# An HGRN2 mixer rebuilt: heads in a pipeline, finer score blocks, fewer passes

## The diff under test

The reference's computation stays. In words:

- **Order of pieces.** PE now does `hf`, `hq`, `hg`, and then `hv` inside the loop, one piece in each of its first four iterations. The transposes stand after the second and third `hq` piece. The output gate's Silu is evicted before the loop.
- **Pipeline.** The loop has 12 iterations. Iteration i holds on PE: decays of head i, the `hv` piece i (i < 4), scores of head i-1, values of head i-2, means of a finished pair (every second i). The queues of ACT and DVE have the same shifts. `e` and `ar` have two sets, for even and odd heads. Scores go to banks of the ring `proj`, no longer to the decays' banks.
- **Decays in two passes.** log_f is held as a high and a low fp32r part (ACT copies, DVE subtracts), the 0/1 matrices are rounded once to fp32r (`hg_matrix`), and each decay is a high and a low matmul, 960 columns per half. Level 1 is left to a 64 column `step`.
- **Levels.** The two multiplications per level become one of 128 x 128 over an access pattern that takes k on even and q on odd blocks (`keys_and_queries`); level 1 has one of 128 x 64. Eight instructions per half, fifteen before.
- **Wide levels in place.** Levels 32 and 64 and the half before are matmuls of just their blocks, put at their place in one bank that a matmul with zeros has cleared (`scores`); ACT copies 384 columns as `blocks` into `ar`.
- **Fine levels by predicated copies.** Diagonal and levels 1 to 16 are matmuls of 128 x 128 or with 64 moving columns; DVE puts them into `ar` with six `copy_predicated` per half, each waiting for the one before (`weights`). The mask multiplication and the sum over levels are gone.
- **Norm inside.** The head norm is cut into its steps, and a pair's steps run in the loop's iterations.

The core of the new loop:

```diff
+                for i in range(12):                                        # PE
+                    if i < 8:
+                        decays(i)
+                    if i < 4:
+                        project(("hv", i), "hgrn_in", (8 + i,), hk, ("dve_out", "hv", i), tm=True)
+                    if 1 <= i < 9:
+                        scores(i - 1)
+                    if 2 <= i < 10:
+                        values(i - 2)
+                    if i >= 4 and i % 2 == 0:
+                        head_norm_pair(("hgrn",), q.o, i // 2 - 2, 1, proj)
+                def scores(hd):
+                    e = q.e[hd % 2]
+                    bank = claim(proj, "blocks", hd)
+                    pe.e.matmul(bank.ap[:, 0:3 * P], zeros, const[:, 0:3 * P], start=True, stop=False, skip_group_check=True)
+                    for z in range(2):
+                        pe.wait_ge(*at("dve_level", hd, z))
+                        for b in (32, 64):
+                            v = q.of_level(e[z], b)
+                            for r in range(0, P, 2 * b):
+                                out = bank.ap[r:r + b, 2 * z * P + r + b:2 * z * P + r + 2 * b]
+                                pe.e.matmul(out, v[:, r:r + b], v[:, r + b:r + 2 * b], start=False, stop=False, skip_group_check=True)
+                    pe.e.matmul(bank.ap[:, P:2 * P], e[0][:, whole:whole + P], e[1][:, whole:whole + P], start=False, stop=True, ...)
+                    for z in range(2):
+                        bank = claim(proj, "score", "hgrn", hd, z)
+                        pe.e.matmul(bank.ap[:, 0:P], kt, qt)
+                        pe.e.matmul(bank.ap[:, P:P + 64], kt, e[z][:, step:step + 64])
+                        for n, b in enumerate((2, 4, 8, 16)):
+                            ...
+                def levels(hd):                                            # DVE
+                    for z in range(2):
+                        after(("act_exp", "hgrn", hd, z), ("act_out", "hq", hd // 2))
+                        for b in (32, 64, 2, 4, 8, 16):
+                            v = q.of_level(e, b).rearrange("p (g r b) -> p r g b", r=2, b=b)
+                            dve.e.tensor_tensor(v, v, q.keys_and_queries(hd, z, b), ALU.mult)...
+                def weights(hd):
+                    for z in range(2):
+                        after(("act_step", "blocks", hd), ("pe_score", "hgrn", hd, z))
+                        dve.e.copy_predicated(ar, mask[:, 0:P], bank[:, 0:P])...
+                        for n, b in enumerate((1, 2, 4, 8, 16)):
+                            after(("dve_placed", hd, z, n))
+                            dve.e.copy_predicated(q.later(ar, b), mask[...], bank[...])...
+                for i in range(12):
+                    if i < 4:
+                        piece_begins("hv", i)
+                    if i < 8:
+                        levels(i)
+                    if i < 4:
+                        ... # copy of hv piece i to q.vz
+                    if 1 <= i < 9:
+                        weights(i - 1)
+                    if i >= 4 and i % 2 == 0:
+                        head_norm_pair(("hgrn",), q.o, i // 2 - 2, 1, ...)
```

More of the change, by code:

```diff
@@ L101, in constants, with level, later @@
     first["ret_decay"] = (tab * P ** -0.5).reshape(P, -1).astype(f)
-    hg = np.zeros((P, 9, P), f)
-    mask = np.zeros((P, 8, P), f)
-    for n, b in enumerate((1, 2, 4, 8, 16, 32, 64)):
+    def level(b):
         same = u // b == t // b
[L109 to L115, removed]
+        return np.where((t // b) % 2 == 1, same & (u <= t), same & (u > t)).astype(f)
+    def later(b):
+        return ((u // (2 * b) == t // (2 * b)) & ((u // b) % 2 == 0))[:, (i // b) % 2 == 1].astype(f)
+    step = (u == t)[:, 1::2].astype(f)
+    decay = [[level(2), level(4), level(8), level(16)]] + [[level(32), level(64), whole.astype(f), step] for whole in (u > t, u <= t)]
+    third = {"hg_decay": np.concatenate([a for part in decay for a in part] + [np.zeros((P, P), f)], 1),
+             "hg_mask": np.concatenate([np.eye(P, dtype=f)] + [later(b) for b in (1, 2, 4, 8, 16)], 1)}
     return always, first, third
@@ L603, in ffn, with means @@
                 norm.end()
-            def means(tag, src, k, what, width):
-                bank = claim(scratch, "mean", *tag, k, what)
+            def means(tag, src, k, what, width, ring):
+                bank = claim(ring, "mean", *tag, k, what)
                 if width == 2:
@@ L613, in means, with head_norm_pair @@
                 return bank
+            def head_norm_pair(tag, o, k, width, ring, out_key=None):
+                if out_key:
+                    for j in range(2):
+                        pe.wait_ge(*at("act_out", *out_key(2 * k + j)))
+                    bank = means(tag, pair(o, k), k, "mean", width, ring)
+                    bank.freed = [("dve_step", "head_center", *tag, k)]
+                pe.wait_ge(*at("act_square", *tag, k))
+                bank = means(tag, flat(rope_tmp[k % 2]), k, "square", width, ring)
+                bank.freed = [("act_step", "head_ln", *tag, k)]
             def head_norm(tag, o, n_tiles, width, out_key, center=False):
                 for k in range(n_tiles // 2):
[L617 to L624, removed]
+                    head_norm_pair(tag, o, k, width, scratch, out_key if center else None)
             def attend(tag, n, scores, blocks, p, pt, values, value_freed, score_freed, between={}):
@@ L941, in hgrn, with turn @@
                 q = Hgrn
-                for j in range(4):
-                    project(("hf", j), "hgrn_in", (4 + j,), hk, ("act_out", "hk", j))
-                for j in range(4):
+                whole, step = 6 * P, 7 * P
+                def turn(j):
                     bank = claim(scratch, "lf_turn", j)
@@ L963, in hgrn @@
                             pe.wait_ge(*at(*f))
[L964 to L968, removed]
+                        hi, lo = (q.lf[:, hd, n, z * P:(z + 1) * P] for n in range(2))
@@ L1820, in attend @@
+                    head_norm_pair(tag, o, k, width, gains, gates, center, more)
             def attend(tag, n, look, settle, blocks, pt, between={}):
```

271 lines of the change are left out of this document (159 added, 112 removed).

## The program it belongs to

```python
def hgrn2_mixer(h, lower_bound, w_in, norm_w, w_out):      # 8 heads of 128
    q, f_pre, i_in, g_out = split(h @ w_in)                # four times 1024 columns
    log_f = logaddexp(log(lb), log1p(-lb) + log_sigmoid(f_pre))
    k = (1 - lb) * sigmoid(-f_pre)
    # per head, over 256 positions, cf = cumsum(log_f), exact whatever the chunk:
    a[t, s] = sum_d q[t, d] * exp(cf[t, d] - cf[s, d]) * k[s, d]     for s <= t
    o[t] = sum_s a[t, s] * v[s]                            # v = i_in
    y = head_rms_norm(o, norm_w) * silu(g_out)
    return y @ w_out
```

## The kernel as it stood

| what | value |
|---|---|
| median of three runs | 2729.24 us |
| profiled execution | 2724.59 us |
| its span, first to last instruction | 2722.8 us |
| mean granted TensorE clock | 0.943 |
| PE, PEld busy | 2447.6, 2306.7 us |
| DVE, ACT, POOL busy | 1770.3, 1220.9, 359.7 us |
| loop over the heads | from 1916.73 to 2051.14 us of the span |
| head norm up to the last tile's first matmul of `mo` | from 2075.95 to 2103.71 us |

### Profiler output for the unedited kernel

The page is one execution under the profiler, slowest core; times in us unless marked ns, Lnnn a source line. Parts: engine busy times, 40 slices in busy tenths (PEclk is TensorE's granted clock), DMA queues, the critical chain, the costliest instruction groups (busy, mean ns, idle before and its releaser), DMA issues.

```text
span 2722.8 us, 43828 instructions
## 1 busy us (share of the span) xinstructions
PE 2447.6 (90%) x18406; PEld 2306.7 (85%) x18406; DVE 1770.3 (65%) x2928; ACT 1220.9 (45%) x1904; POOL 359.7 (13%) x370
## 2 busy tenths in 40 slices
PE   2979989999799899996999999998767999897998
PEld 2968979999689799986999779998546999786998
DVE  4746858877468587665766677766665754565444
ACT  3444455554444554634544455444213543434433
POOL 1010120020101210101301113010001300201201
PEclk9979989999799899987999899999877999998999
DMA  6724856857248577643676236756103665331552
GB/s 269 270 86 166 306 194 245 302 208 274 93 165 307 194 298 277 253 168 128 247 272 224 93 109 257 272 215 224 55 0 107 233 248 181 114 109 62 182 179 89
DMA packets 74111, 522.44 MB, mean 192 GB/s; under 512 B 8214, under 2 KB 8250, under 8 KB 12602
## 3 DMA queue, kind: packets, MB, share of 16 engines
q1 hardware_dynamic: 73914, 519.63, 52.8%
HBM read 518.54 MB, written 1.05 MB: 191 GB/s over the span
## 4 chain that ended last, share of the span: by engine, by line
PE 78%; DVE 9%; DMA 5%; ACT 5%; POOL 1%; issue 1%; SPq 0%; POOLq 0%; DVEq 0%; ACTq 0%
PE banks_b L432 14%; PE banks_b L433 14%; PE banks_b L434 14%; PE banks_a L578 5%; PE banks_a L576 5%; PE banks_a L577 5%; DMA raw<-in_w_mg 4%; DVE w L1557 2%; PE banks_b L468 2%; PE banks_b L467 2%; PE banks_b L469 2%; PE banks_b L450 2%; PE banks_b L451 2%; PE banks_a L611 1%; PE banks_b L456 1%; DVE arena L2149 1%
## 5 line engine op out<-in xcount | busy, mean ns | idle before, releaser
L1557 DVE TENSOR_TENSOR w<-raw,w 128x1024 fp32r<-128x1024 f32 (+1 forms) x716 | 833.3, 1206 | 370.2 <-ACT w L1075 369.9
L432 PE MATMUL banks_b<-h,w 128*128 128x256 f32 x3208 | 928.9, 290 | 22.3 <-POOL h L2220 17.3
L433 PE MATMUL banks_b<-h,w 128*128 128x256 f32 x3208 | 918.5, 286 | 0.0
L434 PE MATMUL banks_b<-h,w 128*128 128x256 f32 x3208 | 917.9, 286 | 0.0
L1075 ACT ACTIVATE w<-raw 128x1024 fp32r<-128x1024 f32 (+1 forms) x716 | 693.2, 1017 | 342.9 <-PE banks_a L578 104.8
L432 PEld LDWEIGHTS banks_b<-h,w 128*128 128x128 f32 x3208 | 626.9, 195 | 28.9 <-issue 24.5
L433 PEld LDWEIGHTS banks_b<-h,w 128*128 128x128 f32 x3208 | 627.3, 196 | 3.6 <-issue 3.4
L434 PEld LDWEIGHTS banks_b<-h,w 128*128 128x128 f32 x3208 | 626.8, 195 | 0.0
L1574 DVE CUSTOM_DVE_ANT_0 raw<-raw,c_rows 128x1024 f32<-128x1024 f32 x288 | 379.1, 1353 | 46.9 <-DMA raw<-in_w_ada 22.3
L576 PE MATMUL banks_a<-y,w 128*128 128x256 f32 x1056 | 299.8, 284 | 0.0
L578 PE MATMUL banks_a<-y,w 128*128 128x256 f32 x1056 | 298.9, 283 | 0.0
(11 more groups left out here) (348 smaller groups left out, 3504.3 us busy)
## 6 DMA issues: line engine op xcount, KB each, us to landing
raw<-in_ada_w SPq DMA_DIRECT2D x96, 1024.0 KB, 5.0
raw<-in_ffn_in SPq DMA_DIRECT2D x88, 1024.0 KB, 5.0
raw<-in_w_ada SPq DMA_DIRECT2D x48, 1024.0 KB, 5.0
raw<-in_w_up SPq DMA_DIRECT2D x44, 1024.0 KB, 5.0
raw<-in_ffn_out SPq DMA_DIRECT2D x44, 1024.0 KB, 4.9
raw<-in_w_in SPq DMA_DIRECT2D x40, 1024.0 KB, 5.1
raw<-in_w_mg SPq DMA_DIRECT2D x24, 1024.0 KB, 5.0
raw<-in_w_down SPq DMA_DIRECT2D x22, 1024.0 KB, 5.0
```

What stands on the lines that cost most here:

```text
L432: pe.e.matmul(out, w[:, k, 0, c], act[:, k0 + k, 0, :], start=(k == 0), stop=False)
L433: pe.e.matmul(out, w[:, k, 0, c], act[:, k0 + k, 1, :], start=False, stop=False)
L434: m = pe.e.matmul(out, w[:, k, 1, c], act[:, k0 + k, 0, :], start=False, stop=(k == kts - 1))
L1557: dve.e.tensor_tensor(lo, raw, hi.bitcast(F32), ALU.subtract).then_inc(*up("dve_w_lo", t, z))
```

## Expected

The head loop was taken as bound by serial order, not by one engine. The stage going from 210.0 to 112 saves 98, plus 3.1 for a wait: 2724.6 becomes 2623.5, plus 4.65 gives 2628 us, range 2608 to 2646.

## On the chip

Run time went down by 3.6%.

The changed kernel takes **2627.6 us** (median of 4 runs, 2622.4 to 2637.8) where the kernel before took 2729.4 beside it (4 runs, 2725.7 to 2735.2): ratio 0.9635, 95% interval 0.961 to 0.9659. 2628 was forecast.

A forecast was written before the change was run, and what follows sets the result against it.

The forecast's parts named there:

- ring: Rival for the loop over heads: engines stay tied in series, 13.0 us per head, + 48, 2676 us; chance 0.06.
- Order more than work: Claim on the old mixer stage, 210.0 us: it is a matter of order more than of work.
- without two of them side by side: Claim on the old head loop: the wait chain visits PE, ACT and DVE singly, 16.98 us from head to head.
- Passes 4 to 7: Loop iterations without an `hv` piece: DVE 7.3 and PE 7.1 level, plus 0.6 for mutual waits, 7.9 each, 31.6.
- the 1.9 and 3.3: Loop's end: 1.9 us for DVE's late start in iterations 4 to 7, 3.3 for the weights of head 7.
- VectorE's 7.3: DVE per head in the new loop: levels 3.1, predicated copies 3.3, norm 0.9, sum 7.3 us.
- The copies' price: Predicated copies on DVE, priced from rows of the same size plus 0.05 handoff: 1.67 us per half, 3.3 per head.
- TensorE's 7.1: PE per head at clock 1.00: decays, zeros, small matmuls, diagonals, shape changes and means, 7.1 us, bounds 5.5 to 9.3.
- The tail: After head 7's weights, uncovered: values 0.7, copy 0.4 and the last pair's norm ring 7.1, 8.2 us.
- the wait's 3.1: PE's wait at L949 for the transposes behind the logarithms: 3.1 us, covered by two `hq` pieces and saved.
- Copies twice: Rival on DVE in the loop: predicated copies cost twice the row, + 21, 2649 us; chance 0.10.
- Lower clock: Rival in the new loop: PE falls to its lower clock and becomes the bound, + 27, 2655 us; chance 0.08.

The follow-up runs named there:

- copies in turn: Changed kernel with the predicated copies of a head's two halves issued alternately: loop stretch 85.13 us against 86.37, ratio 0.9571 to the kernel before.
- copies twice: Changed kernel with every predicated copy issued twice, one after the other: loop stretch 112.02 us against 86.37, ratio 0.9693 to the kernel before.
- levels split: Changed kernel with each level's scaling as two multiplications (keys, then queries) instead of one: loop stretch 92.80 us against 86.37, ratio 0.9645 to the kernel before.
- one pass: Changed kernel with only the first of each decay's two matmuls, low parts left out: loop stretch 86.05 us against 86.37, ratio 0.9616 to the kernel before.
- `v` before the loop: Changed kernel with the four `hv` pieces ahead of the loop: stretch 66.87 us behind 23.0 of pieces, +3.5 in all, ratio 0.9635 to the kernel before.
- the last pair: Changed kernel with one matmul per decay and the two halves' predicated copies alternating: loop stretch 79.34 us against 86.37, ratio 0.9587 to the kernel before.

## Looking back

### Why the prediction was right

- *The number is in part luck.* The start of the first sigmoid, which the change does not touch, moves by 15.7 us between these profiles, so 2627.6 for 2628 is closer than the method can be. What can be held against the record is the saving: 101 us in the sum, 103.5 in the stretch.
- *The method held.* Pricing each pass by its busiest engine gave 7.6, 11.7, 12.4, 12.4 for the first four; they are 7.50, 11.58, 12.32, 12.28. That the order is what makes this sum valid is shown: undone, it costs 53.2 us (the "ring" rival was priced at 48).
- *"Order more than work" and "without two of them side by side" say too much.* The order is about half of the gain, and with PE at 87.0 and DVE at 86.2 of 134.4 us the two overlapped for at least 38.8 us before. The sum does not use either.
- *Passes 4 to 7* were put at 7.9 each, 31.6; they take 27.94 (1972.46 to 2000.40), 7.0 each, TensorE's own time (7.1 in the sum). The allowance of 0.6 for mutual waits was not needed. In turn VectorE ends 7.76 later, not 5.2 (the 1.9 and 3.3): it carries a debt out of the passes that TensorE sets. Together 35.7 for 36.8.
- *VectorE's 7.3* holds: copies 2 x 1.66, levels 2 x 1.55, norm 0.9. The copies' price, the term without a row, was right to 0.01 us per half, by two errors. A copy of 64 columns lasts 0.256 us, not 0.216 (that row did not read PSUM), one of 128 lasts 0.297 for 0.286. The step from the end of one to the start of the next is 0.02 in the chain of waits, not 0.05. That they can't overlap in a chain was right, as the copies in turn show.
- *TensorE's 7.1* is right by two errors: the ten fine matmuls take 2 x (4 x 0.222 + 0.17) = 2.1 per head, not 1.5, and the changes of shape cost nothing that can be seen beside the six wide ones, where 0.8 stood for them. Its lower bound of 5.5 does not come out of its terms, which give 6.3 with nothing for the shapes. ScalarE's two copies take 0.49 and 0.38 us, the 0.9 of the sum, though the rate it names would give 0.64; ScalarE bounds nothing.
- *The tail* is 7.69 (2008.16 to 2015.85) for 8.2, the means being at the full clock. *The moved pieces*: from the first sigmoid to the end of eight more pieces it was 67.09 us, now 63.49, so 3.6 for the wait's 3.1 and nothing else came to light: the table change and the 0/1 matrices are covered.
- *The signs* named: VectorE's longest wait in the loop is 2.34 us instead of under 2, for ScalarE's rounding in pass 0 (until 1931.98), and 2.15 in pass 1; both are in passes with a piece, where TensorE is busy throughout and they cost nothing. The clock is 1.00 and one ring is left, as said.
- *The rivals.* "Copies twice" would have cost 25.7 us (priced at 21). "Lower clock" did not come in the loop, but it was nearer than its 0.08 says, and for another reason than small matmuls: copies twice, levels split, one pass and `v` before the loop all end at a clock between 0.64 and 0.84. In each of them TensorE waits for VectorE before the clock falls; 0.84 us more per head on VectorE were enough for it.

Of the 103.5 us, the order's 53.2, the norm's 16.8, the joint levels' 6.4 and the pieces' 3.5 were each measured by undoing that part, the decays' 13.2 by doubling them. Such prices don't add up where two engines are level, as the last pair shows, and all but the decays' have the clock in them. The other edits were not tried one by one, the predicated copies in place of mask and sum among them.

### What to carry to other kernels

Where the chain of waits visits one engine after another, shift the units of work against each other first, and price each pass by its busiest engine. When two engines come out level, test a cheaper instruction on both together: alone, each edit shows next to nothing. And see to it that TensorE is the one that does not wait inside the loop: here, where it waited for VectorE again and again, that cost a second time, in the clock.

### What the runs showed of the hardware

- In this loop the granted clock goes with TensorE's waits, not with the size of its matmuls. The same 629 records ran at 1.00, so 2.4 GHz throughout, with no waits in the eight passes, and at 0.76 in series: 0.60, so 1.2 GHz for most of the time, in passes where TensorE was left to wait for some 4.4 of 17 us. The fall comes late and outlasts the wait: in the changed kernel's tail TensorE is idle for 2.8 of 7.0 us at 1.00, and busy at 0.54 right behind it. The Trainium skill, "TensorE: Matmul & The Clock Gate", section "A second HAM failure mode: psum-queue depth-cycling", tells of pauses between groups that cycle through PSUM banks. The changed kernel's passes cycle so without pauses and hold 1.00; the kernels that pause behind VectorE fall, as that section has it.
- An fp32 matmul with 64 moving columns against a stationary of 128 takes 0.222 us, little less than one with 128 (0.234), and 0.17 where the stationary is that of the matmul before it; six with 32 or 64 against as many average 0.148, changes of shape included.
- A predicated copy out of PSUM lasts 0.297 us for 128 columns, where a plain copy lasts 0.286, and 0.256 for 64. On the same data the next starts 0.26 us later (2007.27 to 2007.53 in the chain of waits), or 0.33 where the copied runs are of one or two elements (2006.60 to 2006.93); ten in turn with another chain are 0.156 apart.
